# One cosine and sine product for the rotated queries of the latent heads

**Profiler page.** One profiled execution on the slowest core, in us unless ns is written; L12 is line 12 of the kernel. 1 busy time (PEld: TensorE's weight loads), 2 busy tenths in 40 slices (PEclk: granted clock), 3 DMA queues, 4 the chain that ended last, 5 costly groups with the idle time before them and its releaser, 6 DMA issues.

```text
span 1049.9 us, 20436 instructions
## 1 busy us (share of the span) xinstructions
PE 989.0 (94%) x7817; PEld 919.1 (88%) x7817; DVE 751.8 (72%) x1127; ACT 524.6 (50%) x733; POOL 18.0 (2%) x23
## 2 busy tenths in 40 slices
PE   3599999989999999999999999988999999999997
PEld 2498899879888999989898999888988989999997
DVE  2438889996495788876345698999567678788733
ACT  2555355538334555654345544654743466555532
POOL 5000000000000000000000000000000000000001
PEclk8799999999999999999999999999999999999999
DMA  8865545536695354966763545544667635555551
GB/s 303 290 201 163 175 147 183 173 106 214 228 345 177 126 194 163 340 241 240 274 207 98 160 136 170 187 139 153 201 241 279 214 129 183 161 189 173 174 188 41
DMA packets 138952, 202.25 MB, mean 193 GB/s; under 512 B 3416, under 2 KB 114148, under 8 KB 138852
## 3 DMA queue, kind: packets, MB, share of 16 engines
q1 hardware_dynamic: 138501, 200.68, 56.8%
q10 hardware_dynamic: 351, 0.21, 0.1%
HBM read 199.83 MB, written 1.05 MB: 191 GB/s over the span
## 4 chain that ended last, share of the span: by engine, by line
PE 67%; DVE 17%; issue 10%; DMA 2%; SPq 2%; ACT 2%; DVEq 1%; ACTq 0%
PE PB L1280 15%; PE PB L1282 14%; PE PB L1281 14%; DVE wL L862 5%; DVE buf L951 4%; PE SC L1280 2%; PE SC L1281 2%; PE SC L1282 2%; PE MI L1231 2%; DMA raw<-in_w_in 2%; PE PB L1303 1%; DVE rdev L1009 1%; PE ST L1333 1%; DVE cb L1097 1%; PE PB L1304 1%
## 5 line engine op out<-in xcount | busy, mean ns | idle before, releaser
L862 DVE TENSOR_TENSOR wL<-raw,wH 128x2048 fp32r<-128x2048 f32 (+3 forms) x152 | 322.8, 2125 | 120.5 <-ACT wH L606 118.5
L1280 PE MATMUL PB<-hH,wH 128*128 128x256 f32 x1376 | 397.9, 289 | 9.1 <-DVE wL L862 9.1
L1281 PE MATMUL PB<-hL,wH 128*128 128x256 f32 x1376 | 390.6, 284 | 0.0
L1282 PE MATMUL PB<-hH,wL 128*128 128x256 f32 x1376 | 390.5, 284 | 0.0
L606 ACT ACTIVATE wH<-raw 128x2048 fp32r<-128x2048 f32 (+3 forms) x152 | 268.2, 1782 | 121.9 <-DMA raw<-in_w_down 57.8
L1280 PEld LDWEIGHTS PB<-hH,wH 128*128 128x128 f32 x1376 | 265.0, 193 | 24.3 <-issue 13.9
L1281 PEld LDWEIGHTS PB<-hL,wH 128*128 128x128 f32 x1376 | 265.1, 193 | 0.9 <-issue 0.7
L1282 PEld LDWEIGHTS PB<-hH,wL 128*128 128x128 f32 x1376 | 265.2, 193 | 0.0
L951 DVE SCALAR_TENSOR_TENSOR buf<-G,vec,buf 128x256 f32<-128x256 f32 x240 | 98.0, 477 | 0.3
L1303 PE MATMUL PB<-hH,wH 128*128 128x256 f32 x192 | 57.4, 299 | 15.1 <-DVE hL L879 12.3
L1097 DVE SCALAR_TENSOR_TENSOR cb<-PB,vec,cb 128x255 f32<-128x255 f32 (+1 forms) x88 | 36.3, 476 | 32.2 <-ACT cb L753 32.2
(11 more groups left out here) (256 smaller groups left out, 1706.2 us busy)
## 6 DMA issues: line engine op xcount, KB each, us to landing
raw<-in_w_in SPq DMA_DIRECT2D x48, 1024.0 KB, 5.3
raw<-in_w_up SPq DMA_DIRECT2D x44, 1024.0 KB, 5.1
ada<-in_ada_w SPq DMA_DIRECT2D x40, 1024.0 KB, 7.5
raw<-in_w_down SPq DMA_DIRECT2D x22, 1024.0 KB, 4.9
ada_pre<-in_ada_w SPq DMA_DIRECT2D x8, 1024.0 KB, 12.1
raw<-in_w_o SPq DMA_DIRECT2D x8, 1024.0 KB, 8.3
raw<-in_w_out_diff SPq DMA_DIRECT2D x4, 1024.0 KB, 5.1
raw<-in_w_out_conv SPq DMA_DIRECT2D x4, 1024.0 KB, 6.3
```

The costliest lines, as they stand in the source:

```text
L862: dve.tensor_tensor(wL[s][:, 0:size], raw[s][:, 0:size], wH[s][:, 0:size].bitcast(F32), ALU.subtract).then_inc(w_lo[s], 1)
L1280: pe.matmul(out, a, xh(k), start=first and k == 0, stop=False, skip_group_check=True)
L1281: pe.matmul(out, a, xl(k), start=False, stop=False, skip_group_check=True)
L1282: ins = pe.matmul(out, b, xh(k), start=False, stop=last and k == kt - 1, skip_group_check=True)
```

**Starting point.**

| | before |
|---|---|
| time, median of 3 runs (lowest to highest) | 1051.32 us (1051.12 to 1051.36) |
| profiled execution: its time, its span | 1051.65 us, 1049.9 us |
| TensorE products, busy | 989.0 us (94%) |
| TensorE weight loads, busy | 919.1 us (88%) |
| VectorE, busy | 751.8 us (72%) |
| ScalarE, busy | 524.6 us (50%) |
| VectorE busy from 160 to 185, 185 to 210 us (first layer) | 24.82 and 24.67 of 25 us |
| VectorE busy from 660 to 690, 690 to 720 us (second layer) | 29.73 and 29.63 of 30 us |
| chain that ended last, share by engine | PE 67%, DVE 17%, issue 10% |

**Reference program.**

```python
def apply_rope(x, cos, sin):
    x1, x2 = jnp.split(x, 2, axis=-1)
    return jnp.concatenate([x1 * cs - x2 * sn, x2 * cs + x1 * sn], axis=-1)
...
q = (rms_norm(q_lat, q_norm_g) @ w_uq).reshape(bsz, s, 8, 64 + 32)
q_pe = apply_rope(q[..., 64:], cos_r, sin_r)
k_pe = apply_rope(k_rope, cos_r, sin_r)              # one for all heads
qa = concatenate([q[..., :64], q_pe])
ka = concatenate([k_nope, broadcast(k_pe)])
o_a = causal_block_attention(qa, ka, v_a, 1 / sqrt(96))
```

**Change tried.** The 128-partition table `turnM`, in the place of the second half of `cos`, holds cosines on partitions 0 to 95 and sines on 96 to 127. One product of the projected query with this table makes all 128 rows of `qM`; the product and the sum that folded rows 96 to 127 into 64 to 95 are gone. The key's rotated rows 64 to 95 are copied to rows 96 to 127 as well, once a layer. The score products contract over 128 rows, so that the sum is made in the contraction. The table is made at the start by four activations where there were two.

```diff
+        turnM = cos[:, 1, :]
...
-            act.activation(sin[:, :, :], ang[:, :, :], ACT.Sin)
+            act.activation(sin[:, 0, :], ang[:, 0, :], ACT.Sin)
+            act.activation(turnM[96:128, :], ang[96:128, 1, :], ACT.Sin)
             act.wait_ge(s_abs, 1)
-            act.activation(cos[:, :, :], turns[:, :, :], ACT.Sin, bias=half_pi[:, :], scale=-1.0).then_inc(s_table, 1)
+            act.activation(cos[:, 0, :], turns[:, 0, :], ACT.Sin, bias=half_pi[:, :], scale=-1.0)
+            act.activation(turnM[0:96, :], turns[0:96, 1, :], ACT.Sin, bias=half_pi[0:96, :],
+                           scale=-1.0).then_inc(s_table, 1)
...
                 if use == "Rkr":
-                    dve.tensor_tensor(kM[64:96, 0, :], krope[64:96, :], cos[64:96, 1, :], ALU.mult)
-                    link(dve.tensor_tensor(rot_s[64:96, 0, :], krope[96:128, :], sin[96:128, 1, :], ALU.mult))
+                    dve.tensor_tensor(kM[64:96, 0, :], krope[64:96, :], turnM[64:96, :], ALU.mult)
+                    link(dve.tensor_tensor(rot_s[64:96, 0, :], krope[96:128, :], turnM[96:128, :], ALU.mult))
                     link(dve.tensor_tensor(kM[64:96, 0, :], kM[64:96, 0, :], rot_s[64:96, 0, :], ALU.add))
                     link(dve.tensor_copy(kM[64:96, 1, :], kM[64:96, 0, :]))
+                    link(dve.tensor_copy(kM[96:128, :, :], kM[64:96, :, :]))
                     return
                 if use[1] == "M":
-                    c = cos[0:96, 1, :].unsqueeze(1).broadcast_to([96, 2, T])
-                    s = sin[96:128, 1, :].unsqueeze(1).broadcast_to([32, 2, T])
-                    dve.tensor_tensor(rot_s[64:96, :, :], qraw[96:128, :, :], s, ALU.mult)
-                    link(dve.tensor_tensor(qM[0:96, :, :], qraw[0:96, :, :], c, ALU.mult))
-                    dve.tensor_tensor(qM[64:96, :, :], qM[64:96, :, :], rot_s[64:96, :, :], ALU.add).then_inc(roped, 1)
+                    dve.tensor_tensor(qM[:, :, :], qraw[:, :, :], turnM.unsqueeze(1).broadcast_to([P, 2, T]),
+                                      ALU.mult).then_inc(roped, 1)
                     dve.wait_ge(roped, l * 8 + ROPED.index(use) + 1)
                     return
...
-                        q, k = ([s[0:96, m, :] for m in range(2)] for s in (qM, kM))
+                        q, k = ([s[:, m, :] for m in range(2)] for s in (qM, kM))
```

More of the change, by code:

```diff
@@ L159, in constants @@
     return c
-V_LINKS, V_LINKS_UP = 242, 14
+V_LINKS, V_LINKS_UP = 239, 14
 FREE = 1
```

**Effect.** The kernel now needs 0.98% less time.

| | before | after |
|---|---|---|
| time, median (lowest to highest) | 1051.22 us (1051.03 to 1051.36) | 1041.03 us (1040.82 to 1041.53) |
| ratio, 95% interval | | 0.9902 (0.9886 to 0.9918) |
| profiled execution: its time, its span | 1051.65 us, 1049.9 us | 1040.82 us, 1039.0 us |

The kernel is 10.2 us faster (8.6 to 12.0 us by the interval). Its time lies at the lower edge of the range of 1041 to 1047.5 us, and the gain is 2.4 us more than the 7.8 us that were counted.

A forecast was written before the change was run, and what follows sets the result against it. VectorE was taken to set the pace until about 232 us, TensorE after; three rotations at 1.4 us gave 4.2 us a layer, 8.4 for two, less about 0.6: 7.8, so 1043.5 us, range 1041 to 1047.5 us.

The forecast's parts named there:

- the 7.8 us that were counted: Whole kernel: predicted gain, 8.4 us from rotations in two layers less about 0.6 us, giving 1043.5 us.
- VectorE binds ahead of the last tap and TensorE behind it: Token mixer's attention: time taken from VectorE counts before about 232 us and hardly after it.
- One product over 128 partitions costs as much as one over 32 or 96: Latent-head rotation: one product over 128 partitions should again take 0.69 us, with 512 elements per partition.
- 1.4 us for each rotation: Latent-head rotations on VectorE: each saves about 0.69 + 0.68 us plus a link; three of four per layer count.
- 0.6 us taken off for wakes that don't shorten: Deduction of about 0.6 us from the 8.4 us for two layers, for wakes that don't shorten.
- The start: Table made at the kernel's start: its four smaller activations cost a few tenths of a us at most.
- The added copy and the wider contraction: One key copy per layer, some 0.5 us at 106 us; more contraction rows in score products should cost nothing.
- The way to slower: Where TensorE is full: late weight loads or a clock dip cost over 10 us, about 1054 us; slower 0.03.

**Why the prediction was right in the mechanism and short in the size.**

The main cause: VectorE has no pause up to the last convolution tap of each layer, and TensorE waits for it there; each of the three rotations in that stretch now holds VectorE 1.53 to 1.55 us less, and in the two parts of the run that hold these rotations TensorE gained 9.38 of the 10.2 us. With the first three rotations of each layer undone the kernel took 1051.17 us; with the fourth undone instead, 1041.36 us; the changed kernel itself, 1041.03 us.

**VectorE binds ahead of the last tap and TensorE behind it.** Right. From 210 to 235 us VectorE was busy 24.63 of 25 us and TensorE 20.43; the fourth rotation, in the stretch where TensorE is full, was worth nothing, because VectorE only waited longer for ScalarE (2.35 us instead of 0.81).

**One product over 128 partitions costs as much as one over 32 or 96.** Right: 0.676 us against 0.686 and 0.689, all with 512 elements per partition. The Trainium skill's page "VectorE: DVE Perf Modes", in its section on the TRN2 errata, gives the float32 add of two tensors as (N+151)/0.96 ns, 691 ns measured for N = 512, with no term for the partitions; the medians of this case's sum (682 ns) and products lie 0.3 to 2.2% below it.

**1.4 us for each rotation** (two operations saved, and the link between them). Too small. VectorE's operations at the first layer's second rotation, before:

```profile
188.57 2.27 DVE L862 TENSOR_TENSOR wL<-raw,wH 128x2048 fp32r<-128x2048 f32 x1
190.87 0.69 DVE L901 TENSOR_TENSOR rot_s<-qraw,sin 32x512 f32<-32x512 f32 x1
191.57 0.69 DVE L902 TENSOR_TENSOR qD<-qraw,cos 96x512 f32<-96x512 f32 x1
192.29 0.68 DVE L903 TENSOR_TENSOR qD<-qD,rot_s 32x512 f32<-32x512 f32 x1
193.10 0.69 DVE L1015 TENSOR_TENSOR oBL<-latq,oBH 128x512 fp32r<-128x512 f32 x1
```

and after:

```profile
185.47 2.27 DVE L866 TENSOR_TENSOR wL<-raw,wH 128x2048 fp32r<-128x2048 f32 x1
187.67 0.67 DVE L904 TENSOR_TENSOR qD<-qraw,cos 128x512 f32<-128x512 f32 x1
188.47 0.69 DVE L1017 TENSOR_TENSOR oBL<-latq,oBH 128x512 fp32r<-128x512 f32 x1
```

From the weight split to the operation behind the rotation: 193.10 - 188.57 = 4.53 us before, 188.47 - 185.47 = 3.00 us after, 1.53 us less. The two operations with their link are 1.43 of it. The other 0.10 us lies in front: the first operation of the old form, which reads partitions 96 to 127, starts 2.30 us after a split of 2.27 us, behind its end, while the new product starts 2.20 us after it, before its end. The Trainium skill's page "VectorE: DVE Perf Modes", in the section "Two Vector instructions with no wait between them", gives as a model that an instruction is held until every earlier Vector instruction has finished when one of its inputs starts in another group of 32 partitions than the first input of the last instruction that read there, or its output in another group than the last output; these starts agree. The other five rotations ahead of the last taps gave 1.53 to 1.55 us, all six 9.25 us; TensorE gained 9.38 us on the two layers.

**0.6 us taken off for wakes that don't shorten.** Wrong, and this is the step that failed most plainly: nothing in a row stood behind it. The 0.6 us stood for part of VectorE's saved time that would not bring TensorE's work forward. But TensorE's waits in the first layer's stretch (3.1 us for weight splits, 2.1 for the last tap, 1.1 and 0.6 for smaller ones, 6.9 in all) could take up all that VectorE gave: TensorE gained 9.38 us where VectorE's six rotations gave 9.25. After the change 2.3 us for weight splits and 0.8 us for attention weights were left, and none for the last tap. The two terms, 8.4 - 0.6 = 7.8 us counted against 9.38 us, are 1.6 us of the miss of 2.4: 0.85 from the 1.4 us, 0.6 from this one, and 0.1 that lies in neither.

**The start.** Not in the sum beyond "a few tenths" of cost for the four smaller table activations. In the profiled executions the changed kernel was 1.49 us ahead before any rotation. The two reasons seen there are an earlier first weight chunk (the first weight product at 46.73 instead of 47.19 us) and TensorE's granted clock right behind it. The stretch from 47 to 55 us (busy PE, PEld, DVE, ACT and POOL, then the clock), before:

```profile
47.00:55.00 8.00, 7.81 (x46) 7.81 (x47) 8.00 (x15) 4.21 (x7) 0.00 (x0) 0.66 0.04 14
```

and after:

```profile
47.00:55.00 8.00, 8.00 (x58) 8.00 (x59) 8.00 (x14) 4.88 (x8) 0.00 (x0) 0.84 0.03 9
```

In both, TensorE had waited 9 us for the first normalised activations and started at the lower level, 1.2 GHz; it was back at 2.4 GHz at 49.7 us after the change and at 52.4 before (products of 0.28 us instead of 0.41), which makes 58 products in the stretch instead of 46. No way from the table to this lead is seen: ScalarE went on to its next operation at 28.36 us behind the four activations and at 28.38 behind the two, and its high part of the first weight chunk started when the chunk's transfer had landed, at 37.85 us after the change and at 38.31 before. In four further kernels, which all keep the new table and have rotations undone or spare products added, the first weight product started anywhere from 46.55 to 47.26 us, and the profiled executions of all four were ahead of the kernel before at product 200 (57.67 to 58.23 us against 59.05); yet with the new table kept and all rotations undone the kernel took 1051.31 us against 1051.59 us (ratio 0.9998, 0.9988 to 1.0007), and two other kernels that keep the table and give VectorE its old time took 1051.17 and 1051.36 us. So the table gives no measurable part of the 10.2 us. The rest of about 0.8 us (10.2 - 9.4) is of the size by which single executions differ: the 25 of the kernel before reach from 1049.05 to 1052.64 us, and a drop of TensorE's clock in one place instead of another made 1.4 us (last section). That it is this is not shown; it stays open.

**The added copy and the wider contraction.** Right: the copy took 0.42 us (0.5 estimated), at 105 us, and the first score product of a pair 0.275 us over 128 rows as over 96. With two spare products for each rotation, so that only VectorE's time was put back while the doubled key and the 128 rows stayed, the kernel took 1051.36 us, the time of before; together they neither cost nor gain anything that can be measured.

**The way to slower**, late weight loads or a drop of TensorE's clock where TensorE is full. It did not come. Between the start and the end both profiled executions had three short dips of TensorE's granted clock to 1.2 GHz, one in each stretch that VectorE binds (at 185 and 721 us before, at 213 and 711 us after) and one where TensorE is full (at 557 us before, at 551 us after), so the two are compared with the same number of each kind.

**What to carry to other kernels.**

Price an operation on the engine that sets the pace by the distance between the starts of its neighbours, not by its own duration: here the distance gave 1.53 us and the saved durations with a link 1.4. Where the engine has no pause, count every saved microsecond up to the point at which the other engine takes over, and none behind it; the same edit at chunk 30 was worth nothing. TensorE no longer waits for the last tap in the changed kernel, so no run shows that a further microsecond taken from VectorE there would be gained as well. A sum over a few rows can be moved from VectorE into a contraction that has rows to spare, if the extra rows of the other operand are made once for many uses.

**What the runs showed of the hardware.**

A dip of TensorE's clock to its lower level (1.2 of 2.4 GHz) costs by where it falls. The kernel before had one from 185 to 190 us (granted clock 0.66 on average of these 5 us, both levels in it), in the stretch where VectorE sets the pace. In the kernel with the spare products, one fell at the end of that stretch and reached behind it, as TensorE took over. The stretches from 224 to 234 us with the spare products:

```profile
224.00:229.00 5.00, 2.89 (x13) 2.16 (x12) 4.94 (x14) 0.95 (x1) 0.00 (x0) 0.91 0.03 10
229.00:234.00 5.00, 5.00 (x32) 4.81 (x32) 4.53 (x8) 1.72 (x8) 0.00 (x0) 0.75 0.00 0
```

and in the kernel before:

```profile
224.00:229.00 5.00, 2.72 (x14) 2.19 (x15) 4.91 (x11) 1.95 (x2) 0.00 (x0) 1.00 0.18 56
229.00:234.00 5.00, 5.00 (x40) 4.88 (x39) 4.93 (x9) 1.72 (x8) 0.00 (x0) 1.00 0.00 0
```

TensorE had been half idle in both (2.89 and 2.72 of 5 us), and the clock fell in one of them only. Four kernels have the same VectorE time in each rotation ahead of the last taps (4.43 to 4.45 us with the spare products, 4.45 to 4.47 with the three operations), and their dips fell in different places (start of each, us; in the kernel before, the stretches that VectorE binds end at 228 and 732 us):

| | dips | product 200 to the first layer's statistic, us | from there to the second layer's, us | sum, us |
|---|---|---|---|---|
| before | 185, 557, 721 | 172.26 | 500.61 | 672.87 |
| with the new table alone | 227, 558, 722 | 173.69 | 500.78 | 674.46 |
| first three rotations undone | 227, 688, 719 | 173.65 | 499.23 | 672.88 |
| spare products | 228, 688, 719 | 173.63 | 499.32 | 672.95 |

A dip at the end of the first stretch, which reaches to where TensorE is full, made the first part 1.4 us longer than one at 185 us; one at 557 us, where TensorE is full, made the second part 1.4 us longer than one at 688 us, where VectorE binds. The kernel with the table alone had both and is 1.6 us longer in the sum than the others, which had one each. In the kernel before, part of the cost of the dip at 185 us can be seen to go into waiting time: TensorE's listed waits from 155 to 232 us are 6.9 us there and 8.0 us in the other three. Whether a dip in a stretch that VectorE binds costs nothing at all is not shown: no traced execution has either part without a dip. The changed kernel's sum is 663.49 us. Its gain of 4.69 us in each layer holds against the kernel before; against the kernel with the first three rotations undone it is 6.08 and 3.31 us, 9.39 us in all.
